# Rearranging the block-inverse solve of the delta-rule heads, with TensorE's heads in a loop

### Which function is being tuned?

```python
def gated_delta_chunked(q, k, v, g, beta, S0):      # 8 heads, dk = dv = 128
    ...
    gc = jnp.cumsum(g.reshape(B, H, n, C), axis=-1)
    decay = jnp.exp(jnp.where(incl, gc[..., :, None] - gc[..., None, :], -jnp.inf))
    kb = k * beta[..., None]
    lower = jnp.where(strict, jnp.einsum('bhncd,bhnmd->bhncm', kb, k) * decay, 0.0)
    rhs = jnp.concatenate([v * beta[..., None], kb * jnp.exp(gc)[..., None]], axis=-1)
    sol = lax.linalg.triangular_solve(jnp.eye(C, dtype=q.dtype) + lower, rhs, left_side=True, lower=True)
    qk = jnp.einsum('bhncd,bhnmd->bhncm', q, k) * decay
    ...
    def step(S, inp):
        u_i, w_i, qk_i, qd_i, kd_i, gt_i = inp
        v_new = u_i - jnp.einsum('bhcd,bhde->bhce', w_i, S)
        o_i = jnp.einsum('bhcd,bhde->bhce', qd_i, S) + jnp.einsum('bhcm,bhme->bhce', qk_i, v_new)
        S = S * gt_i[..., None, None] + jnp.einsum('bhcd,bhce->bhde', kd_i, v_new)
        return S, o_i
```

### Which lines change?

TensorE's heads go through the same schedule as the other engines' heads: head 0, a loop over heads 1 to 5, heads 6 and 7. The cut of the diagonal blocks goes from ScalarE to GpSimd, and the subtraction that makes the first `ttc` from GpSimd to VectorE. VectorE does one convolution product ahead of the gram products and the ninth tile's products right behind the other eight; TensorE makes the ninth tile's gram before the third q piece. The z pieces of the solve are cut into twelve of four matmuls, one behind the p products and one behind the r products of each level. A wait of GpSimd for the convolution, ahead of `kp`, is dropped.

```diff
--- before.py
+++ after.py
@@ -1492,17 +1492,8 @@
                     k, n = PARTS[x]
                     act.wait_ge(dist_done, 3 * h + x + 1)
                     nc.scalar.activation(lo_t[0:n, 4 * x:4 * x + k, 0:n], qk_t[0:n, 4 * x:4 * x + k, 0:n], ACT.Exp).then_inc(decay_done, 1)
-                take(h, "q", 0)
-                take(h, "q", 1)
-                for x in range(2):
-                    tiles = slice(4 * x, 4 * x + 4)
-                    act.wait_ge(low_done, NT * h + 4 * x + 4)
-                    if x == 0:
-                        wait(act, r_mm, 12 * h)
-                    for b in range(4):
-                        rows = slice(SUB * b, SUB * b + SUB)
-                        nc.scalar.copy(lo_d[rows, tiles, :], lo_t[rows, tiles, rows]).then_inc(cut_done, 1)
-                take(h, "q", 2)
+                for c in range(3):
+                    take(h, "q", c)
                 if not more:
                     act.wait_ge(out_done, 16 * h)
                     act.wait_ge(taken, 3 * unit(h, "q")[0] + 3)
@@ -1761,7 +1752,8 @@
                 n, k = unit(h, "z")
                 low(n, k)
                 gather(h, 2)
-                for t in range(TT):
+                product(h, 2, 1)
+                for t in range(NT):
                     products(t)
                     if not more and t == 3:
                         row_low(0)
@@ -1796,16 +1788,26 @@
                 def turned(lev, x):
 
                     tiles = slice(4 * x, 4 * x + 4)
-                    dve.wait_ge(u_done, 14 * h + 2 * (lev - 1) + x + 1)
-                    nc.vector.transpose(ttc[:, tiles, :].rearrange("p k d -> p (k d)"),
-                                        uc[:, tiles, :].rearrange("p k d -> p (k d)")).then_inc(u_turned, 1)
-
+                    if lev == 1:
+                        dve.wait_ge(mask_done, 4 * h + 2 * x + 1)
+                        if x == 0:
+
+                            wait(dve, s_mm_s, 2 * h)
+                            if isinstance(h, int) and h == 0:
+                                dve.wait_ge(s_stored, 48)
+                        ids = m.cst[:, C_IDS:C_IDS + SUB].rearrange("p (o d) -> p o d", o=1).to_broadcast([P, 4, SUB])
+                        nc.vector.tensor_tensor(ttc[:, tiles, :], ids, mk[:, x, 0, :, :], ALU.subtract).then_inc(u_turned, 1)
+                    else:
+                        dve.wait_ge(u_done, 14 * h + 2 * (lev - 1) + x + 1)
+                        nc.vector.transpose(ttc[:, tiles, :].rearrange("p k d -> p (k d)"),
+                                            uc[:, tiles, :].rearrange("p k d -> p (k d)")).then_inc(u_turned, 1)
+
+                turned(1, 0)
                 base(0)
-                product(h, 2, 1)
-                products(TT)
                 product(h, 2, 2)
                 if not more:
                     row_low(2)
+                turned(1, 1)
                 base(1)
                 product(h, 2, 3)
                 for lev in range(1, LEVELS):
@@ -1894,19 +1896,23 @@
                 pool.wait_ge(decay_done, 3 * h + 3)
                 nc.gpsimd.tensor_tensor(qk_t[0:NS, TT, 0:NS], lo_t[0:NS, TT, 0:NS], m.cst[0:NS, C_TRI4:C_TRI4 + NS], ALU.mult).then_inc(tri_done, 1)
 
-                def masks(x):
+                def diagonal(x):
 
                     tiles = slice(4 * x, 4 * x + 4)
-                    pool.wait_ge(cut_done, 8 * h + 4 * x + 4)
+                    pool.wait_ge(low_done, NT * h + 4 * x + 4)
                     if x == 0:
                         wait(pool, r_mm, 12 * h)
-                        if isinstance(h, int) and h == 0:
-                            pool.wait_ge(s_stored, 48)
+                        pool.wait_ge(tri_done, 3 * h + 3)
+                    else:
+                        pool.wait_ge(mask_done, 4 * h + 2)
+                        wait(pool, u_turned, NTURN * h)
+                    pool.nop(nofuse=True)
+                    for b in range(4):
+                        rows = slice(SUB * b, SUB * b + SUB)
+                        nc.gpsimd.tensor_copy(lo_d[rows, tiles, :], lo_t[rows, tiles, rows]).then_inc(cut_done, 1)
+                    pool.wait_ge(cut_done, 8 * h + 4 * x + 4)
                     first = m.cst[:, C_LEV:C_LEV + SUB].rearrange("p (o d) -> p o d", o=1).to_broadcast([P, 4, SUB])
                     nc.gpsimd.tensor_tensor(mk[:, x, 0, :, :], lo_d[:, tiles, :], first, ALU.mult).then_inc(mask_done, 1)
-                    pool.wait_ge(mask_done, 4 * h + 2 * x + 1)
-                    ids = m.cst[:, C_IDS:C_IDS + SUB].rearrange("p (o d) -> p o d", o=1).to_broadcast([P, 4, SUB])
-                    nc.gpsimd.tensor_tensor(ttc[:, tiles, :], ids, mk[:, x, 0, :, :], ALU.subtract).then_inc(u_turned, 1)
                     k = LEVELS - 3
                     more_levels = m.cst[:, C_LEV + SUB:C_LEV + SUB + k * SUB].rearrange("p (l o d) -> p l o d", l=k, o=1).to_broadcast([P, k, 4, SUB])
                     again = lo_d[:, tiles, :].rearrange("p (o t) d -> p o t d", o=1).to_broadcast([P, k, 4, SUB])
@@ -1923,14 +1929,13 @@
                         rows = slice(SUB * b, SUB * b + SUB)
                         nc.gpsimd.tensor_copy(uu[rows, tiles, rows], uc[rows, tiles, :]).then_inc(put_done, 1)
 
-                masks(0)
-                masks(1)
+                diagonal(0)
+                diagonal(1)
                 pool.wait_ge(low_done, NT * h + NT)
                 wait(pool, p_mm_s, 2 * h)
                 for i in range(2):
                     nc.gpsimd.tensor_tensor(mk_s[:, i, :], lo_t[0:NS, TT, 0:NS], m.cst[0:NS, C_LEV + i * SUB:C_LEV + i * SUB + NS], ALU.mult).then_inc(mask_s, 1)
                 pool.wait_ge(scales, 4 * h + 4)
-                pool.wait_ge(conv_done, 12 * h + 12)
                 nc.gpsimd.tensor_tensor(kp[:, :, :], tok[:, :, 1, :], by_scale(BPE), ALU.mult).then_inc(kp_done, 1)
                 pool.wait_ge(eg_done, h + 1)
                 nc.gpsimd.tensor_tensor(q_t[:, 0:LP], q_t[:, 0:LP], cs[:, 0, 0:LP], ALU.mult).then_inc(q_scaled, 1)
@@ -2103,10 +2108,10 @@
                 grams(2)
                 grams(3)
                 piece(h, "q", 1)
+                grams(4)
                 piece(h, "q", 2)
-                grams(4)
                 piece(h, "z", 0)
-                pe.wait_ge(qk_done, NT * h + TT)
+                pe.wait_ge(qk_done, NT * h + NT)
 
                 def rows(b):
                     return slice(SUB * b, SUB * b + SUB)
@@ -2163,16 +2168,16 @@
                     mm.then_inc(r_mm, 1)
 
                 def between(k):
-                    piece(h, "z", 1 + k // 3, k % 3, 3)
+                    piece(h, "z", 1 + k // 6, k % 6, 6)
 
                 for lev in range(1, LAST):
                     for x in range(2):
                         p_products(lev, x)
-                    between(lev - 1)
+                    between(2 * lev - 2)
                     for x in range(2):
                         r_products(lev, x)
                     if lev == 1:
-                        wait_small((mask_s, 2 * h + 2), (qk_done, NT * h + NT))
+                        wait_small((mask_s, 2 * h + 2))
                         nc.tensor.transpose(m.ps[0:NS, 2, 0:NS], mk_s[:, 0, :], ident[0:NS, 0:NS]).then_inc(p_mm_s, 1)
                     if lev == 2:
                         wait_small((u_done_s, 2 * h + 1))
@@ -2181,10 +2186,12 @@
                     if lev == 3:
                         wait_small((p_moved_s, h + 1), (t_moved_s, h + 1))
                         nc.tensor.matmul(m.ps[0:NS, 3, 0:NS], tt_s[:, :], pp_s[:, :], start=True, stop=True).then_inc(r_mm_s, 1)
+                    between(2 * lev - 1)
                 pe.wait_ge(u_done_s, 2 * h + 2)
                 p_last(0)
                 p_last(1)
-                between(5)
+                between(10)
+                between(11)
                 r_last(0)
                 r_last(1)
 
@@ -2282,9 +2289,7 @@
                 if not more:
                     piece(h, "v", 2)
 
-            first()
-            for h in range(H):
-                head(h)
+            schedule(pe, first, head, lambda: None)
 
 
 def ffn_units(nc, m, sem, w_in, w_out, d_hid, first_hi, first_lo, x, t_val, t_hi, t_lo, pair_mem, hid_hi, hid_lo, gb, rstd, pre, spans, acc, staged):
```

### What did one profiled run look like?

The page is one execution under the profiler, slowest core; times in us unless marked ns, Lnnn a source line. Parts: engine busy times, 40 slices in busy tenths (PEclk is TensorE's granted clock), DMA queues, the critical chain, the costliest instruction groups (busy, mean ns, idle before and its releaser), DMA issues. The chain is left out here.

```text
span 3439.4 us, 70539 instructions
## 1 busy us (share of the span) xinstructions
PE 3311.4 (96%) x28074; PEld 3141.2 (91%) x28074; DVE 1869.3 (54%) x3332; ACT 1459.6 (42%) x3057; POOL 695.5 (20%) x645
## 2 busy tenths in 40 slices
PE   7999999998999999999999999998999899999998
PEld 7999999997888888877889888998999899999998
DVE  6655565764555455544455455554441865556555
ACT  5222235545555555443444344444323722223444
POOL 2323310102122221000022222222001333221000
PEclk9999999999999999999999999999999999999999
DMA  5222236732222222389311111114422322224664
GB/s 165 75 78 83 83 122 215 233 125 68 69 69 69 70 69 69 125 306 381 104 40 52 40 51 51 48 52 134 162 83 75 119 77 85 75 75 152 196 194 141
DMA packets 351893, 385.45 MB, mean 112 GB/s; under 512 B 22492, under 2 KB 259110, under 8 KB 351422
## 3 DMA queue, kind: packets, MB, share of 16 engines
q1 hardware_dynamic: 341606, 347.78, 32.3%
q0 software_dynamic: 9888, 32.88, 2.7%
q10 hardware_dynamic: 84, 0.35, 0.0%
HBM read 305.53 MB, written 75.40 MB: 111 GB/s over the span
## 5 line engine op out<-in xcount | busy, mean ns | idle before, releaser
L673 PE MATMUL ps<-p_hi,w_hi 128*128 128x352 f32 x912 | 305.2, 335 | 1.9 <-PEq L123 1.4
L673 PE MATMUL ps<-p_hi,w_lo 128*128 128x352 f32 x912 | 294.2, 323 | 0.0
L673 PE MATMUL ps<-p_lo,w_hi 128*128 128x352 f32 x912 | 293.6, 322 | 0.0
L1999 PE MATMUL ps<-p_hi,w_hi 128*128 128x352 f32 x840 | 284.2, 338 | 0.0
L1999 PE MATMUL ps<-p_lo,w_hi 128*128 128x352 f32 x840 | 280.5, 334 | 1.4 <-issue 1.3
L1999 PE MATMUL ps<-p_hi,w_lo 128*128 128x352 f32 x840 | 280.1, 333 | 0.0
L673 PEld LDWEIGHTS ps<-p_hi,w_hi 128*128 128x128 f32 x912 | 172.7, 189 | 4.2 <-issue 2.4
L2838 PE MATMUL ps<-op_hid_hi,w_hi 128*128 128x384 f32 (+1 forms) x528 | 170.9, 324 | 3.7 <-DVE w_lo L2513 2.0
L673 PEld LDWEIGHTS ps<-p_lo,w_hi 128*128 128x128 f32 x912 | 173.1, 190 | 0.0
L2838 PE MATMUL ps<-f_hid_hi,w_hi 128*128 128x352 f32 x528 | 171.3, 325 | 1.4 <-DVE w_lo L2513 1.4
L673 PEld LDWEIGHTS ps<-p_hi,w_lo 128*128 128x128 f32 x912 | 171.9, 188 | 0.0
(11 more groups left out here) (698 smaller groups left out, 10359.5 us busy)
## 6 DMA issues: line engine op xcount, KB each, us to landing
w_raw<-in_ffn_w_out_dram SPq DMA_DIRECT2D x136, 256.0 KB, 3.4
w_raw<-in_w_in_dram SPq DMA_DIRECT2D x67, 512.0 KB, 3.9
sa_v<-in_cache_v_dram SPq DMA_DIRECT2D x120, 256.0 KB, 6.8
w_raw<-in_ffn_w_in_dram SPq DMA_DIRECT2D x48, 512.0 KB, 5.0
sa_k<-in_cache_k_dram SPq DMA_DIRECT2D x72, 256.0 KB, 5.5
f_s<-in_ffn_w_out_dram SPq DMA_DIRECT2D x64, 256.0 KB, 3.5
pair_s<-in_ffn_w_out_dram SPq DMA_DIRECT2D x64, 256.0 KB, 3.4
d_hid<-f_gb SPq DMA_DIRECT2D x44, 264.0 KB, 2.1
```

Source lines behind the costliest of these rows:

```text
L673: mm = nc.tensor.matmul(m.ps[:, bank, 0:CH], a[:, k, w], b[:, f, cols(c)], start=(f == 0 and i == 0), stop=(f == KT - 1 and i == 2))
L1999: mm = nc.tensor.matmul(m.ps[:, (k + c) % 2, 0:CH], a[:, k, f * P:(f + 1) * P], x[:, f, cols(c)], start=(j == 0), stop=(j == len(terms) - 1))
```

### What were the times without the change?

| | |
|---|---|
| time, three runs | 3441.17 us median, 3439.28 to 3442.34 |
| profiled execution, its own time | 3441.17 us |
| span of the profile | 3439.4 us |
| TensorE busy | 3311.4 us (96%), 28074 matmuls |
| VectorE, ScalarE, GpSimd busy | 1869.3, 1459.6, 695.5 us |
| mean granted clock of TensorE | 0.983 |
| delta-rule stage | about 1690 to 2440 us of the span, heads about 90 us apart |
| TensorE busy in 1690 to 2440 us | 712.3 of 750 us |

### What was expected?

TensorE, almost always busy in the delta-rule heads, was taken as the bound. Jumps 8.7, register instructions 2 and engines slowing each other 2, less masks 1 and split 3, made about +9 us: 3450 us, between 3430 and 3465.

### What happened to the run time?

Slower: a run takes 1.2% more time than it did.

| | before | after |
|---|---|---|
| time, median (lowest to highest) | 3440.23 us (3432.07 to 3442.34) | 3480.37 us (3477.10 to 3482.59) |
| span of the profile | 3439.4 us | 3478.1 us |
| mean granted clock of TensorE | 0.983 | 0.977 |
| TensorE idle in 1690 to 2440 us of the span | 37.7 us | 57.5 us |

The ratio is 1.012, with a 95% interval of 1.0101 to 1.014: 40 us slower, where +9 us was forecast and +24 us was the upper end of the range.

What follows compares the result with a forecast made beforehand.

Steps and rivals of the forecast that it cites:

- the direction: Whole kernel: slower was given 0.50, same 0.22, faster 0.28.
- the dropped wait of GpSimd: Ahead of GpSimd's kp: the forecast's sum has no term for dropping the wait for the convolution.
- VectorE and GpSimd slowing each other ahead of the gram products, 2 us: Before the fifth gram, an added convolution product may meet GpSimd's mask; TensorE waits tenths, 2 us over eight heads.
- The loop, 8.7 us of jumps and 2 us of register instructions: TensorE's middle heads: four jumps back at 2.17 us make 8.7 us; register instructions for waits add an estimated 2 us.
- The finer split of z, -3 us: TensorE's delta-rule heads: smaller z pieces fill the r-to-p waits, saving 3 us.
- Masks 1 us earlier, worth that in the last head: GpSimd makes ScalarE's copies itself and gives away the subtraction; masks come about 1 us earlier, saving that once.
- The gap inside the p products was to stay: TensorE's p products: the 1.22 us gap has no releaser that the finer split could fill, so it stays.
- The rival that the prediction named: Small products: the split mostly removes 17.0 us of gaps and the 4.8 us wait, giving 3430 us; faster had 0.28.

### Why the prediction missed

The prediction had the direction and not the cause: +9 us from a loop and small waits, with 3465 us as the upper end. The time rose by 40 us, from 3440.23 to 3480.37 us (ratio 1.012, 1.0101 to 1.014). The direction came out by luck: with TensorE's heads written out the changed kernel is as slow (3481.84 us, ratio 1.0117), so the loop, from which the +9 us came, is not what made it slower. Two steps failed: the dropped wait of GpSimd was put at nothing, and a fall of TensorE's granted clock had no term either.

**The main cause is the dropped wait of GpSimd, in the new order of the instructions.** The prediction had no term for it and gave no reason. Without that wait GpSimd starts its products `kp`, `q_t`, `wq` and `kd` 0.02 us behind VectorE's last convolution product, and the product, which takes 1.3 us by itself, lasts 7.85 us, to 1.14 us behind the end of GpSimd's last one. The first update of the solve stands behind it on VectorE, and TensorE waits for that update 34.7 us over seven heads. With the wait put back the product took 1.33 us, TensorE's wait was gone, and the kernel took 3451.31 us beside 3443.75 us: 7.6 us slower than before instead of 40. With TensorE's heads written out instead of looped, the changed kernel took 3481.84 us, and 3443.05 us with the wait put back: 37 us apart by their differences to the kernel before.

The Trainium skill states in "GPSIMD Engine Reference", section "Key points", that GpSimd shares its SBUF interfaces with VectorE and contends there with VectorE's instructions that have two SBUF inputs. The convolution product is one (`xc` and `cs`), and the trace agrees: 1.33 us apart from GpSimd's products, 7.85 us beside them. The trace also shows who lost: GpSimd's `kp` took 2.10 us in both kernels. The runs show the collision and its price; that it is these interfaces over which the two meet was not taken apart by a run.

**Why the wait looked free.** In the kernel before it released nothing late: the product ended 0.28 us before GpSimd came to `kp`, and with the wait dropped from that kernel alone the time stayed at 3443.88 us, beside 3443.75 us (ratio 0.9996). The new order makes the subtraction on VectorE wait for GpSimd's second mask, and the transpose and the product stand behind the subtraction; so the product now starts as GpSimd is done with its masks and comes to `kp`. Which single move of the order suffices was not tried.

**VectorE and GpSimd slowing each other ahead of the gram products, 2 us.** Right in kind: that product took 2.41 us beside two masks, which took 3.56 us together instead of 2.54 us, and TensorE waited 1.8 us over three heads for the ninth gram, 0.9 us at most. The size leans on the loop: with TensorE's heads written out the same wait is 5.2 us over seven heads. The prediction saw this meeting of two engines and not the next one, twelve microseconds further on, where the product took 7.85 us and TensorE stood behind it.

**The loop, 8.7 us of jumps and 2 us of register instructions.** The jumps' gaps came out as forecast: 2.50 us ahead of the first product behind one jump, 9.0 us for the four. (All eight heads, not six, were written out before; the count of four jumps is right.) For the register instructions the prediction had no row. The trace has 370 more of them on TensorE's queue than before, 12.8 us in all; what they cost TensorE no run separates. But the sum was not what the loop costs. In the changed kernel it costs nothing that can be measured (ratio 1.012 with it, 1.0117 without), as other waits shrink beside it: 1.8 instead of 5.2 us for the ninth grams, 1.7 instead of 3.5 us for ScalarE's copies of the tokens. With GpSimd's wait put back it costs 8 us by the medians (3451.31 us with it, 3443.05 us without), though their intervals overlap. Put alone into the kernel before it costs 27 us by the ratio and 34 us by the medians (3478.07 us beside 3443.75 us, ratio 1.0079, 1.005 to 1.0108), with only 5 us more idle time in 750 us: the granted clock fell to 0.89 and 0.91 in two stretches of 150 us that have 0.98 and 0.99 in the kernel before. So the step added gaps and left out the clock, and the cost of the loop depends on what stands beside it.

The instruction that jumps back stands in the trace of the changed kernel, on the queue of TensorE's weight loads (in ns: shortest, median, longest):

```profile
L1265 PEldq COMPARE_BRANCH  x5: 82/3506/3804, 1887.8 to 2273.4; - x5
```

The 82 ns are the fifth one, which leaves the loop; the four that jump back take 3.3 to 3.8 us each. The Trainium skill, "Advanced Engine Details and Errata", section "Control Flow Timing", gives about 108 ns for a compare and branch. The trace is near that where the branch does not jump and far above it where it does, and the measurement decides.

**The finer split of z, -3 us.** Wrong in size, because it depends on what stands beside it. Put beside the loop into the kernel before, it takes back all that the loop alone costs: loop and split together took 3440.78 us (ratio 0.9993), with the clock at 0.98. In the changed kernel with TensorE written out and the wait put back, it and the other moves gave 3443.05 us (ratio 0.9994), no difference in time.

**Masks 1 us earlier, worth that in the last head.** Not so: from the first of VectorE's gram products to the end of GpSimd's last mask it is 9.6 us before (1810.35 to 1819.96) and 9.5 us after (1812.01 to 1821.47), because the second cut took 2.39 us beside VectorE's product where the first took 1.32 us. The wait of TensorE in the last head fell from 4.8 to 4.0 us, which is about the forecast, but not by these moves: with GpSimd's wait put back it is 5.5 us, and 5.4 us with the heads written out as well.

**The gap inside the p products was to stay.** Wrong for the changed kernel, where TensorE stood 5 us in a wait ahead of them: the unexplained gaps ahead of the small products (p and r) fell from 17.0 to 1.3 us. That is why 34.7 us of new waits made only 20 us more idle time. With GpSimd's wait put back these gaps were 10.3 us, and 14.5 us with the heads written out as well, so without the new wait most of them did stay. Beside the 20 us of idle time, the other 19 us of the loss are projection matmuls slowed by the clock (863.5 us against 844.8 us for the same 2520).

The rival that the prediction named, a split that makes the gaps vanish for 3430 us, had its gaps vanish, though not by the split, and the time went the other way.

### What carries over to other kernels?

Before a wait is dropped as idle, look at which instruction of which engine it keeps apart, in the order that holds after the change and not in the old trace: a VectorE product that started together with a row of GpSimd products took six times as long here, and a wait of 1.4 us a head was worth 33 us. Test parts of a change together as well as alone: the loop alone cost 27 to 34 us and nothing beside the split, and the dropped wait alone cost nothing and 33 to 37 us beside the new order. Where TensorE is the bottleneck, read its granted clock by stretches as well as its waits, for half of the loss here was the clock.

### What was not expected of the hardware?

- VectorE's `scalar_tensor_tensor` with two SBUF inputs of 1080 columns was held until a row of four GpSimd products was over, 7.85 us for 1.3 us, in all eight heads (7.83 to 7.85 us), while GpSimd's lost nothing. Elsewhere GpSimd lost too: its first mask of 128 columns took 1.50 us beside a VectorE product, which took 2.12 us, and 0.46 us by itself; four copies took 2.39 us instead of 1.32 us beside a product that kept its 1.33 us.
- With the loop alone, five more microseconds of idle time in 750 us of TensorE's time went with a loss of 27 to 34 us, since the granted clock was more often at its lower level (1.2 GHz) in and behind the solve, where projection matmuls began 0.29 us apart instead of 0.16 us: 0.93 over these 750 us, and 0.97 before. What brings the clock down there stays open.
- TensorE's branch at the end of a loop pass took 3.3 to 3.8 us where it jumped back and 82 ns where it did not.
